# A decoder layer on eight cores: x cast on chip, another order in the last tile's attention rows, shorter last norms, and the last tile's values beside its attention

## The edit

- Start: x of tile 0 came twice, once cast to bf16 by GpSimd's queue and later as f32. Now eight f32 chunks come once, by SyncE's queue, ahead of all else, and ScalarE (even chunks) and VectorE (odd) cast them. The first weight panel comes in two halves, the second issued when the first has landed.
- The matrix of ones is now 1/1024, so the sums are means; the mean's square is worked out by ScalarE.
- Norms 1 and 2 of tile 3 are "bare": x minus the mean is worked out beside the statistics, and LX is then one VectorE operation instead of two. In the last norm GpSimd subtracts for chunks 4 to 7, and a dummy Ln (`PL`) stands after the last `U` unit on ScalarE. The norm that stood among the four held D pairs now goes ahead of their VectorE and ScalarE work, and its f32 rows are made later, among the last U units.
- Rows of tile 3: the first transpose and its copy now stand ahead of the product of the row before, the second transpose ahead of the turn back, and part of the VectorE and ScalarE work of the dealt units behind the exponentials. The first eight C units go without U units between them.
- Tile 3's V units of heads 2 to 7 (six units of 16 matmuls) are dealt into the rows, one behind every second unit; they stood ahead of the rows. The block choice is split into two groups of four heads.
- The other tiles: the norm of tile t - 1 in the rows has its pieces further apart.

```diff
+def bare(t, li):
+
+    return t == 3 and li > 0
...
+SPLIT = (3,)
+
+
+def key_units(t, h0, h1):
+    out = [("K", t, h) for h in range(h0, h1)] + [("Q", t, h) for h in range(h0, h1)]
+    return out + ([("GS", t, g) for g in range(h0 // 4, h1 // 4)] if t >= 2 else [])
+
+
+def value_units(t, i0, i1):
+    return [("V", t, i, sp) for i in range(i0, i1) for sp in range(2)]
+
+
+def woven(units, others, step):
+
+    out, others = [], list(others)
+    for i, x in enumerate(units):
+        out += [x] + (others[:1] if i % step == step - 1 else [])
+        others = others[1:] if i % step == step - 1 else others
+    return out + others
...
+    heads = value_units(t, 1, 4) if t in SPLIT else []
     if t == 0:
-        return mixed(convs[:8], ups(1, 1, 8)) + mixed(convs[8:], downs(1, 1))
+        return woven(mixed(convs[:8], ups(1, 1, 8)) + mixed(convs[8:], downs(1, 1)), heads, 2)
     if t == 3:
-        return mixed(convs, ups(2, 2)) + downs(2, 2, 0, 8 - HELD)
+        return woven(convs[:8] + mixed(convs[8:], ups(2, 2)) + downs(2, 2, 0, 8 - HELD), heads, 2)
     out = mixed(convs[:12], ups(t - 1, 2)) + downs(t - 1, 2)
-    return out + with_norm(mixed(convs[12:], ups(t + 1, 1)), t - 1, 2, 2, 2) + downs(t + 1, 1)
-
-
-def stage_rows(t):
+    return out + with_norm(mixed(convs[12:], ups(t + 1, 1)), t - 1, 2, 2, 4) + downs(t + 1, 1)
+
+
+def stage_rows(t, fill):
...
+        if t == 3:
+            out += A + (turned(p, 0) if p else []) + (product(pp) if pp else []) + [("EX",) + row + (0,), ("EX",) + row + (1,)]
+            out += [("E" if kept_back(u) else "EV",) + u for u in A] + B + (turned(p, 1) if p else []) + (back(pp) if pp else []) + C
+            pp, p = p, row
+            continue
...
+def kept_back(u):
+
+    return u[0] == "D" or (u[0] == "C" and u[3] == 1)
...
-        kqv = [("K", t, h) for h in range(NH)] + [("Q", t, h) for h in range(NH)]
-        kqv += [("V", t, i, sp) for i in range(4) for sp in range(2)]
-        if t >= 2:
-            kqv.append(("GS", t))
+        if t in SPLIT:
+            kqv = key_units(t, 0, 8) + value_units(t, 0, 1)
+        else:
+            kqv = [x for x in key_units(t, 0, 8) if x[0] != "GS"] + value_units(t, 0, 4) + [("GS", t, g) for g in range(2) if t >= 2]
+        end = kqv[-1]
+        both = kqv + fill_of(t)
         if t > 0:
-            kqv = with_norm(kqv, t - 1, 1, 3, 2)
+            both = with_norm(both, t - 1, 1, 3, 2)
         else:
             for c in range(8):
-                kqv.insert(9 + 2 * c, ("LF", 0, 0, c))
+                both.insert(9 + 2 * c, ("LF", 0, 0, c))
+        k = both.index(end) + 1
+        if t not in SPLIT:
+            while both[k][0][0] == "L":
+                k += 1
+        kqv, fill = both[:k], both[k:]
         out += kqv
-        rows, last = stage_rows(t)
+        rows, last = stage_rows(t, fill)
...
-    out += with_norm([("D", 2, 2, n, part) for n in range(8 - HELD, 8) for part in range(2)], 3, 1, 2, 0)
-    out += with_norm([x for x in stage_ffn(3, 2)], 2, 2, 4, 2)
+    held = [("D", 2, 2, n, part) for n in range(8 - HELD, 8) for part in range(2)]
+    out += with_norm(held, 3, 1, 2, 0, False) + [("E",) + u for u in held]
+    units = stage_ffn(3, 2)
+    last = []
+    for i, x in enumerate(units):
+        last += [x] + ([("LF", 3, 1, (i - 3) // 2)] if 3 <= i < 19 and i % 2 else []) + ([("PL",)] if i == 2 * NJ - 1 else [])
+    out += with_norm(last, 2, 2, 32, 2)
     out += [("LM", 3, 2), ("LR", 3, 2)] + [(k, 3, 2, c) for c in range(8) for k in ("LX", "LF")]
...
+TAKEN = {x[1:] for x in PLAN if x[0] == "E"}
+TAKEN_V = {x[1:] for x in PLAN if x[0] in ("E", "EV")}
...
+                if gi == 0 and unit == ("U", 0, 1, 0, 0):
+                    if i == 0:
+                        e.wait_ge(*at("slot0", 0, "front"))
+                elif here["panel"] != gi:
...
+                            e.wait_ge(*at("xca" if k % 2 == 0 else "xcd", k))
...
+                a1, a2 = accs(t, li)
+                e.wait_ge(*at("mm", "LM", t, li, 0))
+                e.activation(out=a1, in_=pbk[bank_of["LM", t, li, 0]][:, :], func=AF.Square).then_inc(*sig("msq", t, li))
...
+            for c in range(0, 8, 2):
+                e.wait_ge(*at("xq%d" % c))
+                e.copy(out=xb[0][:, c, :], in_=xf[:, c * T:(c + 1) * T]).then_inc(*sig("xca", c))
...
+                elif kind == "PL":
+                    e.activation(out=epst[:, 1:2], in_=epst[:, 0:1], func=AF.Ln).then_inc(*sig("lntab"))
...
-                if n > 0 and not (split and n == 8 - HELD):
+                if n > 0 and not (split and n == 8 - HELD) and not (bare(t, li) and n == 7):
                     add_square(t, li, n - 1)
-                if n == 7 or (split and n == 7 - HELD):
+                if n == 7 or (split and n == 7 - HELD) or (bare(t, li) and n == 6):
                     add_square(t, li, n)
+
+            def centre(t, li, c):
+                x = xfc(t, li, c)
+                e.tensor_tensor(out=x, in0=x, in1=mean3 if li == 2 else pbk[bank_of["LM", t, li, 0]][:, :], op=ALU.subtract).then_inc(*sig("xc", t, li, c))
 
             def norm_stats(t, li):
                 a1, a2 = accs(t, li)
-                e.wait_ge(*at("mm", "LM", t, li, 0))
-                e.tensor_scalar(out=a1, in0=pbk[bank_of["LM", t, li, 0]][:, :], scalar1=1.0 / D, scalar2=None,
-                                op0=ALU.mult).then_inc(*sig("lnd", t, li, "mean"))
-                e.wait_ge(*at("lnd", t, li, "mean"))
+                e.wait_ge(*at("msq", t, li))
+                if bare(t, li):
+                    e.wait_ge(*at("mm", "LM", t, li, 0))
+                    if li == 2:
+                        e.tensor_copy(out=mean3, in_=pbk[bank_of["LM", t, li, 0]][:, :]).then_inc(*sig("mean"))
+                        e.wait_ge(*at("mean"))
+                    centre(t, li, 0)
+                    centre(t, li, 1)
                 e.wait_ge(*at("mm", "LM", t, li, 1))
-                e.tensor_tensor(out=a2, in0=a1, in1=a1, op=ALU.mult).then_inc(*sig("lnd", t, li, "msq"))
-                e.wait_ge(*at("lnd", t, li, "msq"))
-                e.scalar_tensor_tensor(out=a2, in0=pbk[bank_of["LM", t, li, 1]][:, :], scalar=1.0 / D, in1=a2,
-                                       op0=ALU.mult, op1=ALU.subtract).then_inc(*sig("lnd", t, li, "var"))
+                e.tensor_tensor(out=a2, in0=pbk[bank_of["LM", t, li, 1]][:, :], in1=a1,
+                                op=ALU.subtract).then_inc(*sig("lnd", t, li, "var"))
+                if bare(t, li):
+                    centre(t, li, 2)
+                    centre(t, li, 3)
 
             def norm_shift(t, li):
+                if bare(t, li):
+                    return
                 a1, a2 = accs(t, li)
                 e.wait_ge(*at("rstd", t, li, 1))
-                e.scalar_tensor_tensor(out=a1, in0=a1, scalar=-1.0, in1=a2, op0=ALU.mult,
+                e.scalar_tensor_tensor(out=a1, in0=pbk[bank_of["LM", t, li, 0]][:, :], scalar=-1.0, in1=a2, op0=ALU.mult,
                                        op1=ALU.mult).then_inc(*sig("lnd", t, li, "nmr"))
 
             def norm_apply(t, li, c):
                 a1, a2 = accs(t, li)
                 x = xfc(t, li, c)
+                if bare(t, li):
+                    if c > 3 and li == 1:
+                        centre(t, li, c)
+                    if c > 3 and li == 2:
+                        e.wait_ge(*at("xcp", t, li, c))
+                    else:
+                        e.wait_ge(*at("xc", t, li, c))
+                    if c == 0:
+                        e.wait_ge(*at("rstd", t, li, 1))
+                    e.tensor_tensor(out=x, in0=x, in1=a2, op=ALU.mult).then_inc(*sig("xhat", t, li, c, 1))
+                    return
                 if c == 0:
                     e.wait_ge(*at("lnd", t, li, "nmr"))
                 e.tensor_tensor(out=x, in0=x, in1=a2, op=ALU.mult).then_inc(*sig("xhat", t, li, c, 0))
...
-            for q in range(4):
-                if q == 0:
-                    feed(0)
-                e.dma_start(out=xb[0][:, 2 * q:2 * q + 2, :], in_=xTv[:, 2 * q:2 * q + 2, 0:T]).then_inc(*landed("xbq%d" % q))
-            e.memset(onesf[:], 1.0).then_inc(*sig("setup", "ones"))
+            first = wpk[0:128 * 2048].rearrange("(p f) -> p f", p=128)
+            e.dma_start(out=ring[0][:, 0:1024], in_=first[:, 0:1024]).then_inc(*landed("slot0", 0, "front"))
+            e.wait_ge(*at("slot0", 0, "front"))
+            e.dma_start(out=ring[0][:, 1024:2048], in_=first[:, 1024:2048]).then_inc(*landed("slot0", 0))
+            e.memset(onesf[:], 1.0 / D).then_inc(*sig("setup", "ones"))
...
+            e.wait_ge(*at("mean"))
+            for c in range(4, 8):
+                x = xfc(3, 2, c)
+                e.tensor_tensor(out=x, in0=x, in1=mean3, op=ALU.subtract).then_inc(*sig("xcp", 3, 2, c))
...
+            for c in range(8):
+                e.dma_start(out=xf[:, c * T:(c + 1) * T], in_=xTv[:, c, 0:T]).then_inc(*landed("xq%d" % c))
```

(78 more changed lines are left out.)

22 lines of the change are left out of this document (10 added, 12 removed).

## What the kernel has to compute

```python
def layer(x):                          # x: (2048, 1024) per core, d_ff 2816
    x = layer_norm(ALPHA * x + 0.5 * swiglu(x, w_up1, w_down1), g1, b1)
    z = x @ w_in                       # q, k, v, h, g_b, g_c, gates: 8 x 1024 columns
    # attention: 8 heads of 128; each query sees its own block of 256 keys (causal)
    # and the 3 past blocks whose mean key gives the highest q . mean(k)
    y_attn = moba_attention(q, k, v) @ w_proj_attn
    y_conv = (g_b * short_conv(g_c * h, conv_w, conv_b)) @ w_proj_conv
    ga, gc = split(sigmoid(gates + b_gate))
    x = layer_norm(ALPHA * x + (ga * y_attn + gc * y_conv) @ w_out, g2, b2)
    return layer_norm(ALPHA * x + 0.5 * swiglu(x, w_up2, w_down2), g3, b3)
```

## Baseline

| | before |
|---|---|
| time of three runs, median | 1866.1 us |
| time of the profiled execution | 1864.06 us |
| its span | 1862.5 us |
| spans of the eight cores | 1858.1 to 1862.5 us |
| PE busy | 1766.0 us, 95% |
| DVE busy | 1075.4 us, 58% |
| ACT busy | 721.0 us, 39% |
| POOL busy | 240.8 us, 13% |
| granted TensorE clock, mean | 0.985 |

### Its profile

How to read it: one execution, slowest core, us unless ns; L and a number is a source line. 1 busy time by engine, 2 the same in 40 slices (tenths; PEclk the granted TensorE clock), 3 DMA queues, 4 the chain that set the end, 5 groups by cost and what they waited for, 6 DMA issues and landing times.

```text
span 1862.5 us, 30857 instructions; the slowest of 8 cores (1858.1 to 1862.5 us)
## 1 busy us (share of the span) xinstructions
PE 1766.0 (95%) x9712; PEld 877.4 (47%) x9712; DVE 1075.4 (58%) x2007; ACT 721.0 (39%) x1553; POOL 240.8 (13%) x459
## 2 busy tenths in 40 slices
PE   6899999999999999999999989999989899898995
PEld 2344544445544444444655534544455555543442
DVE  1125456557555675556766667655767676537425
ACT  1114333344422332253544354434455555514312
POOL 2111111111111111111111101111100000011110
PEclk9999999999999999999999999999999999999997
DMA  9999999999999899999889979999965555798892
GB/s 149 182 168 158 189 174 140 155 200 161 141 137 152 145 179 170 148 201 164 129 128 138 147 121 170 140 153 186 160 103 81 80 86 86 129 148 142 150 169 66
DMA packets 86427, 271.12 MB, mean 146 GB/s; under 512 B 9344, under 2 KB 13440, under 8 KB 86272
## 3 DMA queue, kind: packets, MB, share of 16 engines
q0 software_dynamic: 68000, 235.50, 83.0%
q1 hardware_dynamic: 18272, 33.64, 5.9%
HBM read 487.80 MB, written 16.78 MB: 271 GB/s over the span
## 4 chain that ended last, share of the span: by engine, by line
PE 79%; DVE 10%; issue 5%; ACT 4%; DMA 2%; DVEq 0%; POOL 0%; ACTq 0%; POOLq 0%
PE scr L542 35%; PE pb L542 33%; PE pb L674 3%; PE scr L622 2%; DMA ring<-wpk 2%; PE pb L701 2%; PE scr L656 1%; ACT P L846 1%; PE pb L622 1%; DVE bm L1069 1%; DVE bm L1075 1%; PE pb L696 1%; PE scr L658 1%; DMA xb<-xT 1%; PE scr L595 1%
## 5 line engine op out<-in xcount | busy, mean ns | idle before, releaser
L542 PE MATMUL pb<-xb,ring 128*128 128x512 bf16 x2480 | 580.4, 382 | 5.6 <-DVE tb L936 3.2
L542 PE MATMUL scr<-xb,ring 128*128 128x512 bf16 x2192 | 508.6, 383 | 31.8 <-DMA xb<-xT 14.2
L1199 POOL DMA_DIRECT2D ring<-wpk x441 | 233.6, 531 | 1570.2 <-PE scr L542 621.3
L542 PEld LDWEIGHTS pb<-xb,ring 128*128 128x128 bf16 x2480 | 236.9, 98 | 272.3 <-issue 16.8
L542 PEld LDWEIGHTS scr<-xb,ring 128*128 128x128 bf16 x2192 | 212.4, 99 | 288.5 <-issue 52.2
L542 PE MATMUL pb<-hF,ring 128*128 128x512 bf16 x804 | 181.4, 379 | 0.0
L542 PE MATMUL scr<-hF,ring 128*128 128x512 bf16 x796 | 179.1, 379 | 1.3 <-DVE hF L1149 1.3
L801 ACT ACTIVATE tb<-xf 128x512 f32<-128x512 f32 x80 | 50.4, 631 | 231.7 <-DVE xf L974 197.7
L542 PEld LDWEIGHTS scr<-hF,ring 128*128 128x128 bf16 x796 | 76.7, 98 | 89.7 <-issue 3.2
L542 PEld LDWEIGHTS pb<-hF,ring 128*128 128x128 bf16 x804 | 77.0, 98 | 86.6
L945 DVE TENSOR_TENSOR hF<-tb,scr 128x512 bf16<-128x512 f32 x76 | 52.1, 686 | 107.2 <-PE scr L542 99.1
(11 more groups left out here) (141 smaller groups left out, 1871.4 us busy)
## 6 DMA issues: line engine op xcount, KB each, us to landing
ring<-wpk POOLq DMA_DIRECT2D x441, 512.0 KB, 10.2
xf<-xT SPq DMA_DIRECT2D x4, 2048.0 KB, 30.7
spill<-xf SPq DMA_DIRECT2D x32, 256.0 KB, 14.6
hF<-spill SPq DMA_DIRECT2D x24, 256.0 KB, 13.8
outT<-xf SPq DMA_DIRECT2D x24, 256.0 KB, 10.4
xb<-xT POOLq DMA_DIRECT2D x3, 1024.0 KB, 14.9
KT<-spill SPq DMA_DIRECT2D x8, 256.0 KB, 6.3
outT<-KT SPq DMA_DIRECT2D x8, 256.0 KB, 2.9
```

The source lines that it names most:

```text
L542: ins = e.matmul(pbk[b][:, :], lhsT=w[:, c0:c0 + 128], rhs=rhs(i), start=(opens and i == 0), stop=(closes and i == last), skip_group_check ...
L1199: e.dma_start(out=ring[slot][:], in_=src).then_inc(*landed("slot%d" % slot, gi))
```

## Expected

TensorE, busy 95% of the span, was taken as the bound, with only its idle stretches and low clock to win. Terms of 10, 6, 8.5 and 9 us sum to 33.5: 1866.1 to about 1832.5; predicted 1833 us, range 1819 to 1848.

## On the chip

The edit saved 1.2% of the run time.

| | before | after |
|---|---|---|
| median | 1866.1 us | 1842.4 us (1840.9 to 1843.5) |
| ratio | 1 | 0.9876, 95% interval 0.9856 to 0.9895 |
| span, slowest core | 1862.5 us | 1842.0 us |
| spans of the eight cores | 1858.1 to 1862.5 us | 1836.9 to 1842.0 us |
| mean granted clock | 0.985 to 0.986 | 0.990 to 0.993 |

The kernel is 23.7 us faster, or 1.2% by the ratio. The forecast was 33.5 us, with a range of 1819 to 1848 us that holds the measured time, and a change within 2% had the largest of its chances, 0.61. In some executions of any kernel, cores of one die show a lower granted clock and take longer, and these are left out here: for the kernel with the second transfer of x put back, further down, two executions of four and cores 2 and 3 of its trace.

A forecast was written before the change was run, and what follows sets the result against it.

The forecast's parts named there:

- Start: Kernel start, TensorE's waits for x and weights: earlier first products and 2 MB less to read, 10 us for both.
- Rows of tile 3: Tile 3's rows, TensorE idle 26.9 us in 260: new order plus V units partly filling gaps, 9 us together.
- fewer bytes while the transfers set the pace: Start: with 2 MB less to read most of the 8.6 us weight wait goes; part of the 10 us.
- first products 4 us earlier: Start: the new start brings the first products some 4 us forward; part of the 10 us.
- Norm behind tile 3's mixer: Behind tile 3's mixer: the 5.1 us wait for the cast chunks should go, at a clock of 0.91; 6 us.
- End: Last norm: closer chunks, no table load there and shorter statistics, 8.5 us in all.
- The 4.1 us for one VectorE operation a chunk: End: eight chunks leave ScalarE 0.81 us apart instead of 1.40, 4.1 us in all.
- The 4.3 us for the table load and shorter statistics: End: the 1.28 us table load goes ahead, and about 3 us of statistics with it.
- The strongest way to the other side: Chain lengthens 1.1 us in each of tile 3's 32 rows (35 us), start's 4 us lost: about 1872 us.

## Afterwards

### Why the prediction was right in direction and range, and wrong in two of its terms

The kernel took 1842.4 us, 23.7 less than before; the forecast was 33.5 less, in a range of 1819 to 1848. The main causes are two. The shorter norms 1 and 2 of tile 3: with them as before in the changed kernel, the time rose by 10.1 us to 1852.4. The 2 MB of x that are no longer read a second time in the first 80 us: with that transfer put back alone, the time rose by some 7.5 us, to 1849.2 and 1850.5 us in two runs, nearly as much as with the whole old start (1850.2 us). Of the forecast gain, 9.8 us did not come. The range held the time because it was 29 us wide; its sum was off by 8 us in one term, the rows of tile 3, and by 4.8 us in another, the end.

- **Start, forecast 10 us.** Right in kind and nearly in size: tile 0's first norm sums come 7.7 us earlier, at 140.8 instead of 148.5 us. One reason of the prediction, fewer bytes while the transfers set the pace, is what putting the second transfer of x back alone shows. Its other reason, first products 4 us earlier, failed. They began at 10.3 to 14.6 us on the eight cores, 13.2 in the median; before, at 11.6 to 13.9 us, 12.2 in the median. The first panel's front half, issued at 1.55 us, landed only at 11.1 us on core 0, beside the 2 MB of x that SyncE's queue had issued. And as GpSimd waits for that half, it issued the next six panels from 12.42 us on, where before it issued them from 5.59 us on. This time matters: in the five kernels with the new start the sums come at 138.1 us in the median of the 18 cores whose first product came by 12 us, and at 141.0 us in that of the other 22. The Trainium skill's page "DMA: Bandwidth & Descriptors" says in "Issuing engines are not separate DMA queues" that transfers run on the same 16 engines and interleave whoever started them; the trace fits that, with those 9.6 us for a half panel while x was landing.
- **Norm behind tile 3's mixer, forecast 6 us.** Right in its reason, and 1.9 us too low: the stage behind it went from 141.6 to 133.7 us. The 5 us of waits for the cast chunks are gone, and the granted clock in the 50 us behind the norm's first sums is 1.00, where it was 0.93 before on the same core.
- **End, forecast 8.5 us.** Its size was off: the step from the last norm's sums to the end took 19.5 instead of 23.2 us, 3.7 less. The 4.1 us for one VectorE operation a chunk came, 5.75 us for eight chunks against 10.6. The 4.3 us for the table load and shorter statistics did not: the first chunk left 10.2 us behind the start of the sums, before 9.9. A copy of the mean and subtractions now stand ahead of the variance, and those run against GpSimd: one VectorE subtraction took up to 1.75 us beside it and 0.69 without. With GpSimd's subtractions left out of the changed kernel and done by VectorE, the first chunk left 7.1 us behind the start of the sums, the end took 17.9 us instead of 19.5, and the time was 1840.3 us. So most of the 4.3 us was there to be had, and GpSimd's help took it away.
- **Rows of tile 3, forecast 9 us for order and values together.** This is the step that failed: the rows gained 1.0 us, 301.8 instead of 302.8. The prediction reckoned that the V units would fill gaps of 26.9 us that TensorE has there, in part. They did not: behind the first row's start TensorE waited for 22.0 us with the V units among the rows and for 20.2 us with them ahead (core 0, new order). Of the 22.0 us, 9.1 end on exponentials or on copies of transposes, and 8.9 on VectorE's work for the units dealt in. So the gaps are set by the chain of a row and by VectorE, and more products for TensorE do not shorten these; that fits the waits and was not tested by itself. Before, the V units had hidden VectorE's lag in another place, ahead of the rows, and without them TensorE waited 3.6 us for the last queries there and 1.4 us for a copy of values, where with them ahead it waited 1.8 us for the block choice. With the V units and the block choice in their old places again the changed kernel took 1837.8 us, 4.6 us less, 3.9 of them in the rows. The new order by itself was worth 4.9 us of that stage beside V units put ahead, and 2.8 us beside V units dealt in.
- **The strongest way to the other side**, added work that stretches each row by 1.1 us, did not come: the stage of the rows did not grow. Of its kind there was a loss of 3.9 us, the price of moving the V units.
- **What the prediction left out.** Two stages that it gave no term moved, and nearly cancel. Up to tile 2's block choice the kernel gained 2.4 us, nearly all in some 50 us of tile 1's rows in which tile 0's second norm is dealt; its eight pieces on VectorE stand over 54 us there and stood over 32 us. No run undid that edit. The next stage, to tile 2's mixer norm, lost 3.0 us. About half of that is waits, some 15.6 us against 13.9: among them 2.2 to 2.6 us for the block choice (0.7 before) and 2.4 us for a norm's shift, whose PSUM bank with the sums is now held until that operation and was given free by the mean's copy before. The other half is the clock. Five of the eight cores had two stretches of 3.4 us at 1.2 GHz in that stage, each behind a wait of 2.4 or 2.5 us, where in the kernel before each core had one such stretch. They took 426.5 to 426.8 us. With tile 3's norms put back as before, an edit that does not touch this stage, core 1 had the same waits, 15.6 us in all, but stayed at 2.4 GHz and took 423.8 us, as long as the kernel before. Why the clock fell behind the same wait on one core and not on the other is open.

The same eight products behind the same wait, with 3.5 us from about there by windows (the clock is the third figure from the end), on core 1 of the changed kernel:

```profile
1067.55 3.54 PE L601 MATMUL pb<-xb,ring 128*128 128x512 bf16 x8 [2.43 <-DVE acc L1083]
1067.50:1071.00 3.50, 3.45 (x10) 1.28 (x11) 0.00 (x0) 1.17 (x6) 0.00 (x0) 0.51 0.00 0
```

And on core 1 with tile 3's norms as before:

```profile
1062.87 1.89 PE L596 MATMUL pb<-xb,ring 128*128 128x512 bf16 x8 [2.44 <-DVE acc L1078]
1062.50:1066.00 3.50, 3.13 (x18) 1.62 (x19) 0.12 (x1) 2.61 (x9) 0.00 (x0) 1.00 0.00 0
```

Taken one at a time, start 7.8, norms 10.1, order 3.1 and the values' -4.6 us make 16.4 of the 23.7 us. The rest is not assigned by runs. Part of it is the 2.1 us by which the order and the values' move don't add: in the rows the order gave 4.9 us with the V units ahead and 2.8 with them dealt in. Another part is 1.4 us of the end that stay when the norms are put back as before (21.8 us against 23.2), and times of single kernels differ by a few us through their first products alone.

### What to carry to other kernels

Idle time of the bottleneck engine is not by itself room for more work. Look at what chain sets the gap, and look at what the work hides where it stands now, before it is moved. Where transfers set the pace, count the bytes up to the stall: leaving out the second read of x was worth nearly all that the new start gained. An engine called in to help on the last stretch must be timed with its neighbour's operations beside it, not by its own.

### What the runs showed of the hardware

Two lines of the end by source line, core 1 of the changed kernel (shortest, median and longest in ns):

```profile
L1330 POOL TENSOR_TENSOR KT<-KT x4: 1702/1706/1765, 1825.4 to 1830.4; 128x512 f32<-128x512 f32 x4
```

```profile
L1059 DVE TENSOR_TENSOR KT<-KT x4: 693/1447/1751, 1825.3 to 1829.3; 128x512 f32<-128x512 f32 x4
```

While GpSimd subtracted tiles of SBUF (1.70 us each), VectorE's subtractions with two inputs in SBUF took up to 1.75 us, against 0.68 to 0.69 us in the kernel without GpSimd's part. The VectorE operation between them that took one input from PSUM ran in 0.68 us, undisturbed. The Trainium skill's page "SBUF — State Buffer" says this in "Who interferes with whom": a VectorE instruction with two SBUF inputs contends with a GpSimd instruction that reads SBUF, and one with at most one SBUF input, outside its two-port modes, does not. The trace agrees, with those numbers. By that rule the copy of the mean into SBUF is what put VectorE's subtractions in GpSimd's way; a kernel in which they read the mean from PSUM was not tried.

A lead won in the first 80 us of 1840 was still there at the end: the two kernels that gave it up, by the whole old start or by the second read of x alone, had their first norm sums 6.4 and 6.5 us later and ended 7.8 and some 7.5 us later.
